# The keys' rotated columns on four column tiles, the recurrence's gates on two row sides

## The edit

In the first kind of mixer, group 1 has three banks in place of four. VectorE writes the keys' 32 rotary weight columns, times the norm's gain, from the raw weights into a tile `WR`, and eight float32 matmuls, each 128 rows by 32 columns, multiply them with X itself, two on each of four 32-row parts of one bank. VectorE scales all 128 rows, multiplies them by sine and by cosine, and two matmuls with new constants sum the four parts, one of them turning the halves. In the second kind of mixer each head's 64x64 blocks are stored so that the rows of one head lie beside both of its gates; one matmul per head takes 64 input rows and gives both gates in one bank, where there was one per gate with 128 rows. ScalarE reads each gate in two halves. GpSimd clears nothing. Two of the weight splits stand in another place among the gates. The constants have 64 more columns.

```diff
+        four_rows, four_turned = (consts[:, 8 * P + 17 + i * ROPE:8 * P + 17 + (i + 1) * ROPE] for i in range(2))
...
+        WR = hid_tile("WR", [P, DC, ROPE], 74)
...
-        bd = hid_tile("bd", [P, 16, P], 88)
+        gate_blocks = hid_tile("gate_blocks", [P, DC, P], 88)
...
+        def gate_bank(n, q):
+            return 4 + 2 * (n % 2) + q
...
-                heads = a["w_rg_gates_2"].rearrange("l g (h q) i j -> q i (l g h) j", q=2)
-                e.wait_ge(*pool.at("bd_zero"))
-                for q in range(2):
-                    e.dma_start(bd[q * HD:(q + 1) * HD, :, q * HD:(q + 1) * HD], heads[q]
-                                ).then_inc(*small_in.done(("gate_blocks", q)))
+                e.wait_ge(*pe.at("unit", first_units[8][1]))
+                for g in range(2):
+                    heads = a["w_rg_gates_2"][0, g].rearrange("(h q) i j -> q i h j", q=2)
+                    for q in range(2):
+                        e.dma_start(gate_blocks[half_rows(q), :, half_rows(abs(g - q))], heads[q]
+                                    ).then_inc(*small_in.done(("gate_blocks", g, q)))
...
 # TensorE, mixer of the first kind
-            def with_rope(i, j):
-                first = j * 512 + (i * P if i < 3 else 320)
-                return slice(first, first + P)
+            def keys_rope():
+                e.wait_ge(*vec.at("rope_weights", s, DC - 1))
+                e.wait_ge(*act.at("x_scale", s))
+                for kc in range(DC):
+                    rows = slice(kc % 4 * ROPE, kc % 4 * ROPE + ROPE)
+                    last = e.matmul(ps[7][rows, :], WR[:, kc, :], X[:, kc, :], start=kc < 4, stop=kc > 3)
+                last.then_inc(*pe.done(("in1", s, 3)))
...
-                e.wait_ge(*vec.at("in", s, 1, 3))
-                e.matmul(ps[6][HD:P, :], rot[rows32, HD:P], KR[rows32, :], start=True, stop=True
+                e.wait_ge(*vec.at("k_cos", s))
+                e.matmul(ps[6][rows32, :], four_rows, KR[:], start=True, stop=True)
+                e.matmul(ps[6][turned32, :], four_turned, U[0][:], start=True, stop=True
                          ).then_inc(*pe.done(("k_rotated", s)))
...
-            in_group(1, with_rope, range(4, DC), second_free(s - 1) + [[act.at("x_scale", s)]],
-                     early=lambda: tensor_second_x_squares(e, s))
+            in_group(1, wide, range(4, 7), second_free(s - 1), {3: keys_rope}, lambda: tensor_second_x_squares(e, s))
...
 # TensorE, gates of the recurrence
-                e.wait_ge(*(act.at("lru_r", s, n - 2) if n > 1 else vec.at("in", s, 1, 3)))
-                e.matmul(ps[br][:], bd[:, n, :], XC[:, n, :], start=True, stop=True).then_inc(*pe.done(("lru_r", s, n)))
-                if n > 1:
-                    e.wait_ge(*act.at("lru_i", s, n - 2))
-                e.matmul(ps[bi][:], bd[:, 8 + n, :], XC[:, n, :], start=True, stop=True
-                         ).then_inc(*pe.done(("lru_i", s, n)))
+                e.wait_ge(*(act.at("lru_i", s, n - 2) if n > 1 else vec.at("in", s, 1, 3)))
+                for q in range(2):
+                    last = e.matmul(ps[gate_bank(n, q)][:], gate_blocks[half_rows(q), n, :], XC[half_rows(q), n, :],
+                                    start=True, stop=True)
+                last.then_inc(*pe.done(("lru_gates", s, n)))
...
 # ScalarE, gates
+                for q in range(2):
+                    rr = half_rows(q)
+                    e.activation(LX[rr, n, :], ps[gate_bank(n, q)][rr, :], ACT.Sigmoid, bias=col2("b_rg_gates_2", n)[rr, :]
+                                 ).then_inc(*act.done(("lru_r", s, n) if q else ("lru_r", s, n, 0)))
                 e.wait_ge(*(vec.at("lru_in", s, n - 2) if n > 1 else act.at("x_scale", s)))
+                for q in range(2):
+                    e.activation(G[n % 2][half_rows(q), :], ps[gate_bank(n, q)][half_rows(1 - q), :], ACT.Sigmoid,
+                                 bias=col2("b_rg_gates_2", 8 + n)[half_rows(q), :]
+                                 ).then_inc(*act.done(("lru_i", s, n) if q else ("lru_i", s, n, 0)))
...
             gates(1)
+            fetch(2)
+            gates(2)
             fetch(1)
-            gates(2)
             gates(3)
-            fetch(2)
...
 # VectorE, mixer of the first kind
+            def rope_weights(kp):
+                u = W[s, "in", 1, kp]
+                e.wait_ge(*high.at(u))
+                for j in range(2):
+                    c = j * 512 + 384
+                    e.tensor_scalar(WR[:, 2 * kp + j, :], raw[raw_of(u)][:, c:c + ROPE], pre_gain(s, 2 * kp + j), None,
+                                    ALU.mult).then_inc(*vec.done(("rope_weights", s, 2 * kp + j)))
-            fetch(3)
+            for kp in range(3):
+                rope_weights(kp)
+                fetch(1)
...
+            rope_weights(3)
             fetch(4)
...
-            e.tensor_tensor(KR[rows32, :], ps[7][rows32, :], R[rows32, :], ALU.mult).then_inc(*vec.done(("in", s, 1, 3)))
+            e.tensor_tensor(KR[:], ps[7][:], R[:], ALU.mult).then_inc(*vec.done(("in", s, 1, 3)))
+            e.wait_ge(*vec.at("in", s, 1, 3))
+            e.tensor_tensor(U[0][:], KR[:], sinT[:], ALU.mult).then_inc(*vec.done(("k_sin", s)))
+            e.wait_ge(*vec.at("k_sin", s))
+            e.tensor_tensor(KR[:], KR[:], cosT[:], ALU.mult).then_inc(*vec.done(("k_cos", s)))
...
-            e.tensor_tensor(U[0][rows32, :], ps[6][rows32, :], sinT[rows32, :], ALU.mult)
-            e.tensor_tensor(KR[rows32, :], KR[rows32, :], cosT[rows32, :], ALU.mult).then_inc(*vec.done(("k_cos", s)))
-            e.wait_ge(*vec.at("k_cos", s))
-            e.tensor_tensor(KR[rows32, :], KR[rows32, :], U[0][rows32, :], ALU.add).then_inc(*vec.done(("k_rope", s)))
+            e.tensor_copy(KR[rows32, :], ps[6][turned32, :]).then_inc(*vec.done(("k_turned", s)))
+            e.wait_ge(*vec.at("k_turned", s))
+            e.tensor_tensor(KR[rows32, :], KR[rows32, :], ps[6][rows32, :], ALU.add).then_inc(*vec.done(("k_rope", s)))
...
 # VectorE, mixer of the second kind
             scan_in(1)
+            fetch(2)
+            scan_in(2)
             fetch(1)
-            scan_in(2)
             scan_in(3)
-            fetch(1)
             take(2, UP, 0)
-            fetch(1)
...
 # GpSimd
-                    e.wait_ge(*pe.at("unit", first_units[s][1]))
-                    e.memset(bd[:], 0.0).then_inc(*pool.done(("bd_zero",)))
```

More of the change, by code:

```diff
@@ L39 @@
 ROPE_BASE = 10000.0
-CONSTS = 8 * P + 1 + 16
+CONSTS = 8 * P + 1 + 16 + 64
 KB = 1024
@@ L294, in build_program @@
         TZ = at("TZ", [P, 2, T], F32, g_at)
-        rows32 = slice(HD, HD + ROPE)
+        rows32, turned32 = slice(HD, HD + ROPE), slice(HD + ROPE, P)
+        WR = hid_tile("WR", [P, DC, ROPE], 74)
         PTOK = hid_tile("PTOK", [P, 2, T], 44)
@@ L1084, in gates @@
             def gates(n):
-                br, bi = 4 + 2 * (n % 2), 5 + 2 * (n % 2)
                 e.wait_ge(*vec.at("conv", s, n))
-                e.wait_ge(*small_in.at("gate_blocks", 1))
-                e.wait_ge(*(act.at("lru_r", s, n - 2) if n > 1 else vec.at("in", s, 1, 3)))
-                e.matmul(ps[br][:], bd[:, n, :], XC[:, n, :], start=True, stop=True).then_inc(*pe.done(("lru_r", s, n)))
-                if n > 1:
-                    e.wait_ge(*act.at("lru_i", s, n - 2))
-                e.matmul(ps[bi][:], bd[:, 8 + n, :], XC[:, n, :], start=True, stop=True
-                         ).then_inc(*pe.done(("lru_i", s, n)))
+                e.wait_ge(*small_in.at("gate_blocks", 1, 1))
+                e.wait_ge(*(act.at("lru_i", s, n - 2) if n > 1 else vec.at("in", s, 1, 3)))
[3 more added lines that the diff above has]
+                last.then_inc(*pe.done(("lru_gates", s, n)))
             def pool_map():
@@ L1526, in gates @@
             def gates(n):
[L1527 to L1530, removed]
+                e.wait_ge(*pe.at("lru_gates", s, n))
+                for q in range(2):
+                    rr = half_rows(q)
+                    e.activation(LX[rr, n, :], ps[gate_bank(n, q)][rr, :], ACT.Sigmoid, bias=col2("b_rg_gates_2", n)[rr, :]
+                                 ).then_inc(*act.done(("lru_r", s, n) if q else ("lru_r", s, n, 0)))
                 e.wait_ge(*(vec.at("lru_in", s, n - 2) if n > 1 else act.at("x_scale", s)))
-                e.activation(G[n % 2][:], ps[5 + 2 * (n % 2)][:], ACT.Sigmoid, bias=col2("b_rg_gates_2", 8 + n)
-                             ).then_inc(*act.done(("lru_i", s, n)))
+                for q in range(2):
+                    e.activation(G[n % 2][half_rows(q), :], ps[gate_bank(n, q)][half_rows(1 - q), :], ACT.Sigmoid,
+                                 bias=col2("b_rg_gates_2", 8 + n)[half_rows(q), :]
+                                 ).then_inc(*act.done(("lru_i", s, n) if q else ("lru_i", s, n, 0)))
                 e.wait_ge(*vec.at("lambda"))
@@ L1595, in scalar_mix2 @@
                 if g == 0:
-                    e.wait_ge(*pe.at("lru_i", s, 7))
```

(5 more changed lines are left out.)

## The program it belongs to

```python
# mixer of the first kind (stages 1 and 5)
h = rmsnorm(x, g_mix_pre[i])
(sb_q, sb_k, sb_v, c_q, c_kv, k_rope_raw, cv_b, cv_c, cv_h) = jnp.split(h @ w_in[i], split_at, axis=-1)
k_rope = rope(k_rope_raw[:, :, None, :], pos)[:, :, 0, :]       # 32 columns

def rope(x, pos):
    ...
    x1, x2 = xf[..., :half], xf[..., half:]
    return jnp.concatenate([x1 * cos - x2 * sin, x2 * cos + x1 * sin], axis=-1)

# recurrence in the mixer of the second kind (stage 8)
xh = xc.reshape(b, s, RNN_HEADS, RNN_HEAD_DIM)                  # 16 heads of 64
gates = jnp.einsum('bshi,ghij->gbshj', xh, w_gates).reshape(2, b, s, RNN_WIDTH)
gates = gates + b_gates[:, None, None, :]
r = jax.nn.sigmoid(gates[0])
i = jax.nn.sigmoid(gates[1])
```

## The kernel as it stood

| | us |
|---|---|
| time, median of 3 runs (lowest to highest) | 2870.24 (2869.75 to 2871.24) |
| the profiled execution, its own time | 2870.94 |
| its span | 2868.9 |
| TensorE matmul, busy | 2844.2 (99%) |
| TensorE weight load, busy | 2379.2 (83%) |
| VectorE, busy | 1547.3 (54%) |
| ScalarE, busy | 1149.9 (40%) |
| GpSimd, busy | 37.6 (1%) |

### One profiled run, no edit

How to read it: one execution, slowest core, us unless ns; L and a number is a source line. 1 busy time by engine, 2 the same in 40 slices (tenths; PEclk the granted TensorE clock), 3 DMA queues, 4 the chain that set the end, 5 groups by cost and what they waited for, 6 DMA issues and landing times.

```text
span 2868.9 us, 35356 instructions
## 1 busy us (share of the span) xinstructions
PE 2844.2 (99%) x14262; PEld 2379.2 (83%) x14262; DVE 1547.3 (54%) x2263; ACT 1149.9 (40%) x1819; POOL 37.6 (1%) x39
## 2 busy tenths in 40 slices
PE   8999999999999999999999999999999999999999
PEld 7888897598888898888986788888887889888887
DVE  5443456755442475442557664433776756766437
ACT  4232353653232563332535543323643535322235
POOL 0000000000000000000000000000001100000000
PEclk9999999999999999999999999999999999999999
DMA  4333323133333223333232223333232223333331
GB/s 150 96 96 103 121 60 79 34 92 107 96 97 100 83 82 110 96 96 96 77 95 59 89 78 99 96 95 118 74 85 85 92 81 96 102 104 96 103 118 59
DMA packets 201122, 264.91 MB, mean 92 GB/s; under 512 B 34688, under 2 KB 154368, under 8 KB 200960
## 3 DMA queue, kind: packets, MB, share of 16 engines
q1 hardware_dynamic: 200816, 262.46, 30.2%
q10 hardware_dynamic: 144, 0.19, 0.0%
HBM read 258.41 MB, written 2.10 MB: 91 GB/s over the span
## 4 chain that ended last, share of the span: by engine, by line
PE 91%; DVE 4%; ACT 2%; DMA 1%; issue 1%; SPq 0%; ACTq 0%; DVEq 0%
PE banks L536 28%; PE banks L538 28%; PE banks L537 28%; PE banks L938 1%; DVE WL L439 1%; PE banks L960 1%; ACT WH L434 1%; PE banks L997 1%; PE banks L949 1%; DVE Y L1714 1%; DVE HL L1631 0%; DVE X L1720 0%; DMA raw<-in_w_o 0%; PE banks L1001 0%; DVE G L1689 0%
## 5 line engine op out<-in xcount | busy, mean ns | idle before, releaser
L536 PE MATMUL banks<-HH,WH 128*128 128x512 f32 (+1 forms) x3176 | 1158.2, 365 | 16.5 <-DVE HL L1631 14.8
L537 PE MATMUL banks<-HH,WL 128*128 128x512 f32 (+1 forms) x3176 | 1147.9, 361 | 0.0
L538 PE MATMUL banks<-HL,WH 128*128 128x512 f32 (+1 forms) x3176 | 1147.7, 361 | 0.0
L439 DVE TENSOR_TENSOR WL<-raw,WH 128x1024 fp32r<-128x1024 f32 (+1 forms) x482 | 581.5, 1210 | 1024.4 <-ACT WH L434 1023.5
L434 ACT ACTIVATE WH<-raw 128x1024 fp32r<-128x1024 f32 (+1 forms) x482 | 501.3, 1044 | 1036.6 <-PE banks L538 823.9
L536 PEld LDWEIGHTS banks<-HH,WH 128*128 128x128 f32 x3176 | 601.6, 189 | 114.5 <-DVE WL L439 12.8
L537 PEld LDWEIGHTS banks<-HH,WL 128*128 128x128 f32 x3176 | 601.8, 189 | 93.2 <-issue 1.9
L538 PEld LDWEIGHTS banks<-HL,WH 128*128 128x128 f32 x3176 | 601.5, 189 | 90.8
L536 PE MATMUL banks<-HIDH,WH 128*128 128x512 f32 (+1 forms) x1056 | 377.7, 358 | 0.0
L538 PE MATMUL banks<-HIDL,WH 128*128 128x512 f32 (+1 forms) x1056 | 376.8, 357 | 0.0
L537 PE MATMUL banks<-HIDH,WL 128*128 128x512 f32 (+1 forms) x1056 | 376.8, 357 | 0.0
(11 more groups left out here) (253 smaller groups left out, 1936.0 us busy)
## 6 DMA issues: line engine op xcount, KB each, us to landing
raw<-in_w_up SPq DMA_DIRECT2D x264, 256.0 KB, 3.1
raw<-in_w_down SPq DMA_DIRECT2D x112, 512.0 KB, 3.5
raw<-in_w_gate SPq DMA_DIRECT2D x168, 256.0 KB, 2.8
raw<-in_w_in SPq DMA_DIRECT2D x68, 512.0 KB, 3.7
raw<-in_w_ple_gate SPq DMA_DIRECT2D x24, 512.0 KB, 3.6
raw<-in_w_out SPq DMA_DIRECT2D x16, 512.0 KB, 3.8
raw<-in_w_rg_out SPq DMA_DIRECT2D x8, 512.0 KB, 3.6
raw<-in_w_o SPq DMA_DIRECT2D x8, 512.0 KB, 3.6
```

Source lines behind the costliest of these rows:

```text
L439: e.tensor_tensor(WL[tile_of[u]][:, 0:n], raw[raw_of(u)][:, 0:n], WH[tile_of[u]][:, 0:n].bitcast(F32), ALU.subtract).then_inc(*low.done((u,)))
L536: e.matmul(o, wh, ah, start=start, stop=False, skip_group_check=skip)
L537: e.matmul(o, wl, ah, start=False, stop=False, skip_group_check=skip)
L538: return e.matmul(o, wh, al, start=False, stop=stop, skip_group_check=skip)
```

## Expected

TensorE was taken to bound the kernel. Savings of 6.4 us (keys) and 5.8 (gates), less 0.5 for added work, made 11.7 us: 2858.5 us predicted, range 2855 to 2864.

## On the chip

The edit hardly moved the run time (-0.14%).

| | us |
|---|---|
| after, median of 20 runs (lowest to highest) | 2866.53 (2864.94 to 2867.61) |
| before, median of 20 runs beside them | 2870.32 (2869.32 to 2871.71) |
| ratio, 95% interval | 0.9986 (0.998 to 0.9992) |
| the profiled execution after, its own time | 2864.94 |
| its span, after / before | 2862.8 / 2868.9 |

The account below looks back on a forecast made before the run.

Parts of the forecast that it names:

- TensorE bounds the kernel around the change: Whole kernel: TensorE is 91% of the chain of waits, its matmuls start without gaps there, so TensorE time counts.
- Four column tiles overlap: Keys, two mix stages: 8 float32 matmuls take about 2.1 us, replacing 24 matmuls of 5.4; saves 3.2 us a stage.
- 5.4 less 2.1: Keys, each mix stage: 24 split-product matmuls of 5.4 us go, 8 float32 matmuls of about 2.1 us come.
- Two row sides overlap: Recurrence's gates: 16 products costing 13.8 us become eight pairs of 64 input rows, some 8 us; 5.8 us saved.
- The added work lies off the path: VectorE products and ScalarE sigmoids added: about 10 us off the path, charged 0.5 us as both engines have slack.
- about 10 us in all: Added work: eight narrow and two full-width VectorE products a stage, two more ScalarE sigmoids per gate tile.
- The strongest way to the other side: Keys and gates: no tile overlap; keys 1.5 us, rotation 0.9 more a stage, gates save nothing: 2875 us; slower: 0.04.

## Looking back

### Why the prediction was wrong

The main cause of the outcome: the change saved some 12 us of TensorE's work, as was forecast, and then made TensorE wait once, for 5.28 us, for VectorE to empty the first PSUM bank of projection group 2 in the second kind of mixer; the clock fell to half in the gap and cost 2.0 us more. With that read moved ahead of the third weight split and of the product of gate 3, and nothing else, the kernel took 2857.54 us in place of 2866.53, where 2858.5 had been forecast.

Point by point:

- *TensorE bounds the kernel around the change.* Right. It was 91% of the chain of waits before and after, and what it no longer had to do came off the time wherever it was not made to wait.
- *Four column tiles overlap; each mixer of the first kind saves 3.2 us, 6.4 in all.* Right, although the forecast's own terms, 5.4 less 2.1, make 3.3. The eight float32 products took 1.85 us where single file makes 6.9, and with the keys' part alone the kernel took 2863.59 us against 2870.06, 6.5 us less. The Trainium skill, "TensorEngine Tiling (Array Packing)", Key Properties, says that different tiles can load weights and multiply in parallel; the trace agrees, with two rotation products that start at the same 431.15 us.
- *Two row sides overlap; the gates' 16 products save 5.8 us.* Right for TensorE, within the scatter: four products took 1.99 us where single file would need 3.44, and by the starts in the two traces each of the four places gave 1.3 us, 5.2 in all; by the times, with the bank read moved, the gates' part was worth 2863.59 - 2857.54 = 6.05 us.
- *The added work lies off the path, both engines have slack and weights are split ahead, charge 0.5 us.* This is the step that failed. The term of 0.5 us cost 9.0 by the times, 2866.53 - 2857.54. The forecast spoke of slack and priced no single wait; what mattered was the order of work on ScalarE and VectorE at one place. The added work was more, too, than the "about 10 us in all": ScalarE was busy 12.0 us longer and VectorE 4.2. Before the change group 2's first bank was free 1.1 us before TensorE wanted it. Three things then moved against each other: TensorE came 1.3 us sooner, counted from the start of gates 2 and 3, each gate tile took ScalarE four sigmoids of 64 rows, 2.81 us, where it had taken two of 128, 1.14 us, and a weight split that waits for TensorE's last unit of group 2 was put between the sigmoids of gates 2 and 3. With the keys' part in, the gates of before and only the new order, the gap was 3.73 us and the time 2869.83 us; with the gates of after and the old order, the gap was 3.43 us and the time 2863.59; with both, 5.28 us. Either alone uses up the slack, so the two do not add. The prediction looked at the reordered splits only for whether weights came in time. They did; it was the bank read behind them that came late.
- *The strongest way to the other side was that tiles would not overlap.* The wrong danger: both kinds of tile overlapped. That was a matter of the changed instructions themselves, while the loss came from what stood in line behind them.
- *The clock.* It was in no term. The granted clock went from 1.00 to 0.75 over the gap and stood at 0.50, 1.2 GHz, for the stretch behind it, then returned to 2.4 GHz. The Trainium skill, "TensorE: Matmul & The Clock Gate", What's actually happening, describes the clock as gated to half when the array has been idle; the trace agrees, with 0.50 behind a gap of 5.28 us.

The sum: 2857.54 us with the read moved, plus 5.28 and 2.0 for gap and clock, makes 2864.8 us; the profiled run of the changed kernel took 2864.94, and that of the kernel with the read moved 2857.67. The median of the changed kernel's 20 runs is 1.6 us above its profiled run, and they spread from 2864.94 to 2867.61. The eight runs under 2866.1 us had a mean granted clock of 0.999, the nine over 2867 us one of 0.997 or 0.998, so the longer runs had more time at the low clock. The traces show only the low end, so where the longer runs had it is open.

### What to carry to other kernels

When a change shortens the busiest engine and lengthens another's work beside it, list, for each PSUM bank or tile that the busy engine is about to reuse, who empties it and what stands ahead of that instruction in its engine's program. Write the slack in microseconds next to the time that moves; VectorE's busy share of 54% said nothing about it. Do not put a weight split that waits for the busy engine's next milestone ahead of work on which a bank's release hangs. And price a gap on TensorE at its length plus what the stretch at half clock behind it costs: here 7.3 us for a gap of 5.28.

### What the runs showed of the hardware

- Eight float32 products of 128 rows by 32 columns over 512 tokens on four column tiles took 1.85 us, 3.7 times faster than at 0.86 us each in single file. Four products of 64 rows on two row sides had a duration of 1.99 us, 3.44 / 1.99 = 1.7 times faster.
- A ScalarE sigmoid of 64 partitions by 512 had a duration of 0.68 us, one of 128 by 512 before the change 0.69: halving the partitions bought nothing. From the first sigmoid of a gate tile to the instruction behind the last, four halves took 2.81 us and two whole ones 1.14, so that reading each gate in two halves more than doubled the time. Why the halves did not follow each other as closely as the whole ones is open.
- The clock fell around gaps of 5.28, 3.73 and 3.43 us, each time with a pitch of 0.43 us in place of 0.23 for seven or eight matmuls in a row. In the gap of 5.28 us it had fallen before work began again (0.75 on average over the gap). In the other two it fell just after work had begun again, and the cost was nearly the same, nine matmuls in 3.72 us where the full-speed pitch makes 2.0. These are the gap of 3.43 us and the start behind it, in the kernel with the splits in the order of before, and then the start behind the gap of 3.73 us, in the kernel with the new order and the gates of before:

```profile
2145.80:2149.10 3.30, 0.00 (x0) 0.00 (x0) 2.30 (x4) 2.39 (x3) 0.00 (x0) 1.00 0.00 0
2149.20:2149.60 0.40, 0.40 (x2) 0.32 (x3) 0.40 (x1) 0.00 (x0) 0.40 (x1) 0.81 0.35 31
```

```profile
2148.60:2152.20 3.60, 0.00 (x0) 0.00 (x0) 2.42 (x4) 2.82 (x4) 0.00 (x0) 1.00 0.05 7
2152.30:2152.70 0.40, 0.37 (x2) 0.31 (x3) 0.40 (x1) 0.00 (x0) 0.39 (x1) 0.82 0.52 87
```
